# Sixteen expert pairs in another order: an empty pair after every three full ones instead of every two

### What is the reference?

```python
def hier_moe(x, w_group, b_group, w_expert, b_expert, w_gate, w_up, w_down):
    t = x.reshape(B * S, D)
    g_prob = jax.nn.softmax(t @ w_group + b_group, axis=-1)
    g_val, g_idx = lax.top_k(g_prob, 1)                  # one of 4 groups
    ...
    e_val, e_idx = lax.top_k(e_prob, EXPERT_TOP_K)       # two of its 4 experts
    ...
    combine = jnp.einsum('tk,tke->te', weights, jax.nn.one_hot(expert_id, N_EXPERTS))
    hid = jax.nn.silu(jnp.einsum('td,edf->tef', t, w_gate)) * jnp.einsum('td,edf->tef', t, w_up)
    hid = hid * combine[:, :, None]
    out = jnp.einsum('tef,efd->td', hid, w_down)         # D_EXPERT = 256
```

### Which lines change?

The pairs are taken in another order, and the lone unit's pair is at the fifth place instead of the fourth. Nothing else differs; each pair does the same work.

```diff
 NE, NU, NB = 16, 32, 16
-ORDER = (0, 1, 2, 15, 3, 4, 14, 5, 6, 13, 7, 8, 12, 9, 11, 10)
-LONE = 3
+ORDER = (0, 1, 2, 3, 15, 4, 5, 6, 14, 7, 8, 9, 13, 10, 11, 12)
+LONE = 4
 IDS_AFTER = {1: 3, 3: 1, 5: 2}
```

### What did one profiled run look like?

The page is one execution under the profiler, slowest core; times in us unless marked ns, Lnnn a source line. Parts: engine busy times, 40 slices in busy tenths (PEclk is TensorE's granted clock), DMA queues, the critical chain, the costliest instruction groups (busy, mean ns, idle before and its releaser), DMA issues.

```text
span 2375.3 us, 29966 instructions
## 1 busy us (share of the span) xinstructions
PE 2248.4 (95%) x11672; PEld 1079.5 (45%) x11672; DVE 1289.2 (54%) x2596; ACT 1246.4 (52%) x2225; POOL 210.7 (9%) x288
## 2 busy tenths in 40 slices
PE   7999999999999999999999999989997999989995
PEld 3434554444444444444444456453334444654333
DVE  5565855457455456876654675553236645544223
ACT  6644666667567666666765754532126665422222
POOL 0000000000001330000000000111221000101231
PEclk9999999999999999999999999999998999999997
DMA  5220012222323201222223221549964230438995
GB/s 199 89 109 1 1 72 72 106 107 74 117 86 121 94 36 71 90 106 76 81 101 118 88 90 54 205 179 406 408 264 155 99 136 18 166 114 351 415 426 230
DMA packets 68588, 340.31 MB, mean 143 GB/s; under 512 B 11766, under 2 KB 12076, under 8 KB 54092
## 3 DMA queue, kind: packets, MB, share of 16 engines
q1 hardware_dynamic: 51408, 267.67, 29.4%
q0 software_dynamic: 17040, 70.74, 7.9%
HBM read 368.72 MB, written 23.10 MB: 165 GB/s over the span
## 4 chain that ended last, share of the span: by engine, by line
PE 82%; DVE 8%; ACT 4%; issue 3%; DMA 2%; POOL 1%; DVEq 0%; SPq 0%; ACTq 0%; POOLq 0%
PE PB L405 12%; PE PB L400 12%; PE PB L406 12%; PE PB L3356 9%; PE PB L3382 4%; PE PB L1731 3%; PE PB L1732 3%; PE PB L1735 3%; PE PB L451 1%; PE PB L453 1%; PE PB L452 1%; PE PB L3308 1%; PE PB L462 1%; DVE WS L320 1%; ACT junk L261 1%
## 5 line engine op out<-in xcount | busy, mean ns | idle before, releaser
L405 PE MATMUL PB<-AS,WS 128*128 128x512 f16 x1352 | 512.5, 379 | 1.3 <-DVE WS L320 1.3
L406 PE MATMUL PB<-AS,WS 128*128 128x512 f16 x1352 | 512.4, 379 | 0.0
L400 PE MATMUL PB<-AS,WS 128*128 128x512 f16 x1352 | 484.7, 379 | 2.5 <-DVE AS L1200 2.5
L320 DVE SCALAR_TENSOR_TENSOR WS<-raw,sc,WS 128x1024 f16<-128x1024 f32 (+3 forms) x288 | 328.2, 1188 | 88.8 <-ACT WS L307 88.8
L307 ACT ACTIVATE WS<-raw,sc 128x1024 f16<-128x1024 f32 (+3 forms) x288 | 288.5, 1057 | 72.1 <-DVE sc L287 71.8
L261 ACT ACTIVATE junk<-raw 128x1024 f16<-128x1024 f32 (+3 forms) x288 | 280.0, 972 | 7.0
L3356 PE MATMUL PB<-T 128*64 128x512 f32 x736 | 219.7, 606 | 21.7 <-issue 16.4
L405 PEld LDWEIGHTS PB<-AS,WS 128*128 128x128 f16 x1352 | 132.3, 98 | 163.9 <-issue 5.5
L400 PEld LDWEIGHTS PB<-AS,WS 128*128 128x128 f16 x1352 | 132.3, 98 | 163.0 <-DVE AS L1200 4.1
L406 PEld LDWEIGHTS PB<-AS,WS 128*128 128x128 f16 x1352 | 132.3, 98 | 158.9 <-issue 3.0
L3462 ACT ACTIVATE T<-PB 128x256 f32<-128x256 f32 (+1 forms) x32 | 12.1, 378 | 282.2 <-PE PB L3356 272.1
(11 more groups left out here) (636 smaller groups left out, 3588.3 us busy)
## 6 DMA issues: line engine op xcount, KB each, us to landing
T<-in_moe_up SPq DMA_DIRECT2D x26, 2048.0 KB, 13.1
raw<-in_w_up SPq DMA_DIRECT2D x22, 2048.0 KB, 7.8
T<-in_moe_down SPq DMA_DIRECT2D x26, 1024.0 KB, 15.1
raw<-in_w_down SPq DMA_DIRECT2D x16, 1408.0 KB, 6.0
raw<-in_w_in_even SPq DMA_DIRECT2D x8, 2048.0 KB, 7.8
raw<-in_w_in_odd SPq DMA_DIRECT2D x8, 2048.0 KB, 7.7
moe_y<-X SPq DMA_DIRECT2D x30, 512.0 KB, 10.6
WS<-in_moe_up SPq DMA_DIRECT2D x6, 2048.0 KB, 16.2
```

The lines of the kernel that those rows point to most:

```text
L320: e.scalar_tensor_tensor(lo[q], raw[q], s, hi[q], MUL, SUB).then_inc(*k.s("dve_split").up("lo", i, q))
L400: return e.matmul(bank, wh[:, q, c, :], act.lo[c], start=False, stop=c == kt - 1)
L405: e.matmul(bank, wh[:, q, c, :], act.hi[c], start=c == 0, stop=False)
L406: e.matmul(bank, wl[:, q, c, :], act.hi[c], start=False, stop=False)
```

### What were the times without the change?

| | |
|---|---|
| time, median of 3 runs | 2378.32 us (2373.43 to 2381.76) |
| profiled execution: own time, span | 2377.48 us, 2375.3 us |
| TensorE (PE) busy | 2248.4 us, 95% of the span |
| VectorE, ScalarE busy | 54%, 52% |
| first expert layer: up product of place 0, of place 15 | from 1580.63 us, from 1764.95 us |
| second expert layer: the same | from 2132.47 us, from 2321.91 us |
| moved by the software queue (GpSimd's), 1575 to 1785 us | 22.68 MB |
| the same, 2120 to 2345 us | 32.52 MB |

### What was predicted before the run?

The prediction took TensorE and DMA as close limits in the expert stages; first layer about 2 us longer, second about 6 us shorter, so 2378 - 4 = 2374 us, 2362 to 2386 in 8 of 10 cases.

### What happened to the run time?

The edit hardly moved the run time (+0.19%).

| | before | after |
|---|---|---|
| time, median of 13 runs | 2378.32 us | 2382.53 us |
| ratio to before, 95% interval | | 1.0019 (1.001 to 1.0028) |
| span of the profiled execution | 2375.3 us | 2381.2 us |
| first expert stage (first up product to the end of the last) | 191.34 us | 199.61 us |
| second expert stage | 199.27 us | 199.52 us |

The new order is slower by about 4 us, some 0.2%. The two expert stages together are 8.5 us longer in the profile, nearly all of it in the first. The rest of the program, the same instructions in both, took 2.6 us less; in the kernels run for this study the stretch between the two stages alone scattered from 358.0 to 361.4 us.

A forecast was written before the change was run, and what follows sets the result against it.

The forecast's parts named there:

- The first layer comes out about 2 us longer, the second about 6 us shorter: Expert layers: new waits of some 12 us against 10 in the first, 11 against 17 in the second.
- the sum over single waits: Waits and slow products counted along each layer's chain: some 12 us in the first layer, 11 in the second.
- 1 us at place 7 and 4 us at place 11 for the third full pair in a row: Places 7 and 11: the third consecutive full pair was estimated to wait 1 and 4 us.
- the right rate: Expert stages: three full pairs and one empty give 48 us of TensorE against about 53 us of DMA.
- 5 us gained at the end of the second layer: Second layer's last pair: pair 3's weights, asked for one pair earlier, save 5 of some 6 us of transfer there.
- the early start of pair 3's weights: Pair 3's weights asked for one pair earlier, while the DMA has room: some 6 us of transfer gained.
- Up to 3.5 us of new wait for the token rows: Place 5: rows took 11.92 us to land, covering product now 3.60 us; slower products behind cost up to 2.8 us.
- Strongest case for the other side: Backlog over both triples: each layer waits 5 us more at place 11, first layer gains nothing at its end; 2388 us.

### Why the prediction failed

Places are counted from 0 here; a full pair moves some 6 MB of weights, an empty one next to nothing, and both cost TensorE 12 us. A stage is the 16 places of one layer; each place begins with its up product, the first matmuls on the pair's weights. The lone unit is the half pair whose place the change moves from 3 to 4; a triple is three full pairs in a row. The forecast was 2374 us, 4 us faster than before; the new order took 2382.53 us, 4 us slower. That these two lie so near each other is no merit of the forecast: larger gains and losses nearly cancel in both.

The main cause: up to place 11 the new order is limited by the DMA, and it has more to transfer by then. Three full pairs to one empty put pair 9 at place 11, where the old order had it at place 13 and pair 8 at 11. From the start of the first stage to the start of place 11's up product the DMA moved 56.5 MB after and 49.8 MB before (56.0 and 49.9 in the second layer). Place 11 started 11.2 us later (9.7 in the second layer), and the DMA was busy for 96% of the stretch up to it, for 93% before. At the 421 GB/s that it moved in a busy stretch of the kernel before, those 11.2 us can be split by an estimate into 15.9 us for the 6.7 MB more, less 4.7 us because the DMA reaches its full load sooner (49.8 MB are 118.3 us at that rate, out of 133.4 before; 56.5 MB are 134.2 out of 144.5 after); in the second layer 14.6 less 4.9. TensorE spent the 11.2 us as idle time, 6.8 us, and as slower products behind the waits, 4.4 us (granted clock 0.96 in place of 1.00).

- "The first layer comes out about 2 us longer, the second about 6 us shorter": they came out 8.3 and 0.3 us longer. The step that failed is the sum over single waits, put at some 12 us in the first layer and 11 in the second. It took 1 us at place 7 and 4 us at place 11 for the third full pair in a row, and up to 3.5 us with 2.8 us of slower products for the token rows. Counted the same way the new order had 17.6 and 17.7 us. In the first layer the rows cost 5.5 us and 2.8 us of slower products, and weights were waited for at places 7, 9, 10 and 11 (1.1, 2.2, 3.3 with 1.8 us of slower products, 0.9): most of it at places 9 and 10, the first two pairs of the second triple, which the sum had at nothing. The prediction had the right rate, 53 us of DMA for 48 us of TensorE per group of four places, but did not add it up to the place by which each pair must have landed: 5 us too much in each of the two groups with a triple up to place 11 would have made about 10, near the 11.2 and 9.7 measured.
- "5 us gained at the end of the second layer, where the last pair waits 4.31 us": that wait and the slow product behind it did go, and what follows place 11 became 9.4 us shorter. But the early start of pair 3's weights had been counted as the gain at the end, and it was not: with the lone unit's move alone, which brings that early start, the last pair still waited 4.70 us and ran 9.97, and with the order of the triples alone, without it, the last pair did not wait. The relief came with the rest of the order; in the whole change place 11 of this layer starts 9.7 us later. In the first layer there was nothing to get back: its last four places had no wait for weights before, so only 2.9 us returned, the slow product behind the old wait at place 11. The layers differ by what overflows: GpSimd's queue moved 22.7 MB in the first stage and 32.5 MB in the second.
- "Up to 3.5 us of new wait for the token rows": larger (5.5 and 3.9 us, for 0.4 and 0.2 before), but not the cause of the loss. With the token numbers that the fetch needs computed one place earlier the wait was gone and the kernel took 2384.11 us (ratio 1.0029), not less, and place 11 started 0.2 us later in the first layer and 1.4 us earlier in the second. With the lone unit's move alone, where the same wait stands, the kernel took 2380.6 us (1.0019): by the trace the DMA then had room (busy share 0.86) and the stalled TensorE freed no slot for it, so the wait may cost something there, which no run tested by itself.
- "Strongest case for the other side: the backlog grows over both triples" was the right mechanism, with 2388 us given as its time; the kernel took 2382.53. It had the wait at place 11; in the first layer most of it came before, at places 9 and 10, and in the second the end gave back 9.4 us. With the order of the triples alone, the lone unit left where it was, it took 2391.06 us (1.0059).
- That the bytes set the start of place 11 was shown by taking some away: with the token numbers early and only a quarter of the down weights of pairs 0 to 7 loaded, the new order's place 11 started 10.7 us earlier in the first layer than with all of them (134.1 us after the start of the stage for 144.8), and the time went from 2384.11 us to 2365.89 (ratios 1.0029 and 0.9957). The old order with the same two edits took 2363.92, the two stages together 1.3 us less than the new one's. That sum hides 5.0 us more in the first layer and 3.6 us less in the second; place 11 was still 4.4 and 4.1 us later in the new order. Whether bytes explain this rest too, no run shows.

The waits were for transfers of two queues that seem to share one limit: the row gather of GpSimd's queue took 12.94 us beside the sync engine's weight loads. The Trainium skill, "DMA: Bandwidth & Descriptors", section "Issuing engines are not separate DMA queues", says that transfers from all issuing engines run on the same 16 DMA engines and interleave. The trace fits this: up to place 11 the packets of the sync engine's queue took 73.1% of the 16 engines' time and those of GpSimd's 22.7%, and the sum of both stays at 413 to 430 GB/s in the 20 us stretches from 1640 to 1720 us.

Why the rest of the program took 2.6 us less in the profiled execution was not settled; no experiment touched it.

### What carries over to other kernels?

When the order of work sets when transfers are due, add up the bytes that must have landed by each place and compare them with what the DMA can have moved by then; here the place where this sum was worst, place 11, moved with the bytes, and a wait taken away ahead of it came back, for the most part, as waits for weights. Light work put between heavy transfers pays only while transfers run behind it: light places left over at the end, as in the first layer here with the DMA at a busy share of 0.57, are wasted. Before a wait is removed, look at what the same engine would wait for next.

### What did the runs show of the hardware?

Not every idle stretch of TensorE was followed by slow products, and its length alone did not tell which: 2.14 us before place 7 of the second layer was followed by an up product of 8.78 us, 2.22 us before place 9 of the first by one of 7.09 us (both in the new order; granted clock 0.81 and 1.00). Behind 5.5 us of idle time the down product's matmuls started 0.85 us apart, with the granted clock at 0.50 from 1637 to 1642 us, before they came back to 0.43 us apart with the clock at 1.00: the two to one of the levels 1.2 and 2.4 GHz. The Trainium skill, "TensorE: Matmul & The Clock Gate", section "What's actually happening", describes a clock gate with these two levels that follows how busy the array has been, and these starts agree. A short wait for weights thus cost up to 3.0 us on top of itself: in the kernel before, 2.95 us of idle time in the first layer were followed by an up product of 10.00 us in place of 7.02.
